# Delta heads: the 2x2 base of the block inverse made on VectorE from the gram, and the q-k products moved behind the levels

**Trace summary.** The page is one execution under the profiler, slowest core; times in us unless marked ns, Lnnn a source line. Parts: engine busy times, 40 slices in busy tenths (PEclk is TensorE's granted clock), DMA queues, the critical chain, the costliest instruction groups (busy, mean ns, idle before and its releaser), DMA issues. The chain is left out here.

```text
span 1970.8 us, 38928 instructions
## 1 busy us (share of the span) xinstructions
PE 1836.0 (93%) x16056; PEld 1323.0 (67%) x16056; DVE 1036.5 (53%) x2067; ACT 618.9 (31%) x1338; POOL 81.7 (4%) x59
## 2 busy tenths in 40 slices
PE   5999999999999999998888799979889899999997
PEld 2566666666666666544666687767776687888886
DVE  3567676767676776211135468774555792320101
ACT  2335344544444453202024243233332440100000
POOL 1000000001010110000000000010000000000000
PEclk7999999999999999998999899989999899999999
DMA  9131313111111112031311433231102223443434
GB/s 355 68 99 43 109 44 109 54 66 44 34 34 33 35 44 77 0 135 68 114 63 43 158 135 115 78 115 56 48 34 77 85 108 111 167 154 145 170 150 150
DMA packets 52237, 183.63 MB, mean 93 GB/s; under 512 B 5856, under 2 KB 9312, under 8 KB 51808
## 3 DMA queue, kind: packets, MB, share of 16 engines
q1 hardware_dynamic: 52064, 181.18, 25.5%
HBM read 179.06 MB, written 2.10 MB: 92 GB/s over the span
## 5 line engine op out<-in xcount | busy, mean ns | idle before, releaser
L878 PE MATMUL banks<-u,w_ring 128*128 128x512 f32 x768 | 367.6, 604 | 5.1 <-DVE u L711 5.1
L379 PE MATMUL banks<-u,w_ring 128*128 128x256 f32 x1056 | 250.9, 389 | 8.4 <-PEq L188 8.4
L379 PEld LDWEIGHTS banks<-u,w_ring 128*128 128x128 f32 x1056 | 199.3, 195 | 42.3 <-issue 17.5
L878 PEld LDWEIGHTS banks<-u,w_ring 128*128 128x128 f32 x768 | 138.3, 192 | 115.0 <-issue 103.5
L403 PE MATMUL banks<-u,w_ring 128*128 128x256 f32 x640 | 138.4, 379 | 0.5 <-PEq L188 0.5
L403 PEld LDWEIGHTS banks<-u,w_ring 128*128 128x128 f32 x640 | 121.5, 190 | 17.3 <-issue 0.8
L910 DVE SCALAR_TENSOR_TENSOR acc<-raw,hc,acc 128x512 f32<-128x512 f32 x128 | 107.8, 842 | 4.5
L3476 PE MATMUL banks<-gated,w_ring 128*128 128x512 f32 (+1 forms) x288 | 96.8, 498 | 1.8 <-PEq L188 1.8
L3476 PEld LDWEIGHTS banks<-gated,w_ring 128*128 128x128 f32 x288 | 54.6, 190 | 44.1 <-issue 40.8
L3476 PE MATMUL banks<-ffn,w_ring 128*128 128x256 f32 x352 | 77.9, 385 | 3.0 <-PEq L188 3.0
L3476 PEld LDWEIGHTS banks<-ffn,w_ring 128*128 128x128 f32 x352 | 68.0, 193 | 12.9 <-issue 3.3
(11 more groups left out here) (530 smaller groups left out, 3081.2 us busy)
## 6 DMA issues: line engine op xcount, KB each, us to landing
w_ring<-in_w SPq DMA_DIRECT2D x289, 512.0 KB, 5.5
gated<-in_ada SPq DMA_DIRECT2D x32, 512.0 KB, 4.6
h<-in_h SPq DMA_DIRECT2D x2, 2048.0 KB, 10.7
hold<-h SPq DMA_DIRECT2D x1, 1024.0 KB, 5.2
h<-hold SPq DMA_DIRECT2D x1, 1024.0 KB, 9.4
out<-u SPq DMA_DIRECT2D x8, 128.0 KB, 1.9
const_base<-in_const SPq DMA_DIRECT2D x1, 896.0 KB, 13.1
const_part<-in_const SPq DMA_DIRECT2D x1, 640.0 KB, 4.5
```

The source lines that it names most:

```text
L379: mm = self.nc.tensor.matmul(place, self.st.chunk(g % 2, slot)[:, P * k:P * k + P], self.src(k), start=(k == 0), stop=(k == KT - 1))
L878: mm = nc.tensor.matmul(self.places[m % len(self.places)][:, :], (st.slot(m) if g is None else st.chunk(g % 2, m))[:, P * k:P * k + P], u[ ...
```

**Timings so far.**

- time, median of 3 runs: 1971.18 us (1970.96 to 1972.32)
- profiled execution: 1972.61 us, its span 1970.8 us
- TensorE (PE) busy: 1836.0 us, 93%
- VectorE (DVE) busy: 1036.5 us, 53%
- ScalarE (ACT) busy: 618.9 us, 31%
- stretch 576 to 597 us (levels of a head): PE, DVE busy: 20.83 and 13.57 us of 21.00
- stretch 568 to 576 us (start of that head): PE, DVE busy: 8.00 and 7.59 us of 8.00

**Task.**

```python
gc = jnp.cumsum(ch(g.astype(F32)), axis=-1)
decay = jnp.exp(jnp.where(lower, gc[..., :, None] - gc[..., None, :], -jnp.inf))
kb = kc * bc[..., None]
a = jnp.where(strict, jnp.einsum('bhncd,bhnsd->bhncs', kb, kc) * decay, 0.0)
t_inv = lax.linalg.triangular_solve(eye + a, jnp.broadcast_to(eye, a.shape),
                                    left_side=True, lower=True, unit_diagonal=True)
u = jnp.einsum('bhncs,bhnse->bhnce', t_inv, vb)
w = jnp.einsum('bhncs,bhnsd->bhncd', t_inv, kb * jnp.exp(gc)[..., None])
qk = jnp.einsum('bhncd,bhnsd->bhncs', qc, kc) * decay
```

**Modification.** Ahead of each head's levels, VectorE makes the blocks of 2 without `a_t`: `cells` multiplies the gram's 64-wide diagonal blocks by the masks of the base, `weights` multiplies the exp of the log decay of each token by the beta of its neighbour (swapped by four small matmuls, `swap`), and `base` multiplies both and subtracts from the unit matrix. The four transposes of `a_t` and the masking of their results go. The waits of the first border and of the transposes of k and v are put anew, and VectorE's order at the end of a head is changed: two of the four `chain`, both outputs, then the base, then the last two `chain`. `prod` moves to another tile, and the four `qkd` products are made behind levels 1 to 4, one each. One projection tile's product moves from behind the transposed outputs to ahead of them (REST, 3 to 4).

```diff
@@ -160,7 +160,7 @@
-    SIZE = 60
+    SIZE = 66
     FIRST = 120
@@ -453,8 +453,8 @@
 OUT_BEGUN, OUT_GROUP, OUT_BANKS = 3, 5, (6, 7, 5, 0, 1, 2, 3, 4)
-NGC, BETA, BEND, NEG_EG, EG, GL = range(6)
-QUANT = 6
+NGC, BETA, BEND, NEG_EG, EG, GL, EA = range(7)
+QUANT = 7
 PER_HEAD = QUANT * 4 * TT
@@ -482,6 +482,7 @@
     x, e, r, lg, gx = (tmp[:, i, :] for i in range(5))
+    ea = tmp[:, 6, :]
     half_c = tmp[:, 5, 0:2 * KT]
@@ -614,6 +615,7 @@
             front.rows(pe, 3)
+            front.swap(pe)
             front.products(pe, DN_GROUP * KT - front.at)
@@ -649,6 +651,8 @@
             front.keep(act, link, 1)
+            act.wait_ge(s["g_ready"], 1)
+            link(nc.scalar.activation(ea, lg, ACT.Exp), s["e_ready"])
             act.wait_ge(s["ex"], 1)
@@ -732,14 +736,16 @@
             dve.wait_ge(s["sums"], 1)
+            dve.wait_ge(s["e_ready"], 2)
             for d in range(2):
                 link(put(BETA, r, d))
+                link(put(EA, ea, d))
             link(nc.vector.tensor_scalar(lg, sums[:, 0:P], -1.0, None, ALU.mult))
...
             front.conv(dve, link, 1)
-            dve.wait_ge(s["e_ready"], 4)
+            dve.wait_ge(s["e_ready"], 5)
             for d in range(2):
@@ -755,6 +761,10 @@
             front.silu(dve, link, 3)
+            front.cells(dve, link)
+            front.weights(dve, link)
+            front.base(dve, link, 0)
+            front.base(dve, link, 1)
             for c in range(4):
@@ -776,7 +786,7 @@
     LAST, SCAN, REST = 1, (((0, 2, 1, 1), (2, 2, 1, 2), (2, 2, 1, 2), (3, 3, 1, 0)), ((0, 2, 1, 1), (2, 2, 1, 1), (2, 2, 1, 1), (2, 3, 1, 0)),
-                           ((0, 2, 1, 1), (2, 2, 1, 2), (2, 2, 1, 2), (3, 3, 1, 0))), (2, 2, 3)
+                           ((0, 2, 1, 1), (2, 2, 1, 2), (2, 2, 1, 2), (3, 3, 1, 0))), (2, 2, 4)
     with ExitStack() as es:
@@ -805,7 +815,7 @@
         inv, invt_c = cells(acc[:, 0:2, :]), cells(acc[:, 2:4, :])
-        prod = dec[:, :, :].rearrange("p a x -> p (a x)").rearrange("p (d s t e) -> p d s t e", d=2, s=2, t=TT)
+        prod = spare[:, 0:2, :].rearrange("p a x -> p (a x)").rearrange("p (d s t e) -> p d s t e", d=2, s=2, t=TT)
         low = y[:, 2, :].rearrange("p (j t e) -> p j t e", j=2, t=TT)
@@ -825,8 +835,11 @@
         ms = sb("ms", [P, 2 * TT])
-        k_sq, k_inv, v_up = (sb(name, [P, TT]) for name in ("k_sq", "k_inv", "v_up"))
+        k_inv, v_up = (sb(name, [P, TT]) for name in ("k_inv", "v_up"))
         eps_of = [sb(f"o_eps{i}", [P, TT]) for i in range(2)]
+        pair_w = state[:, 1, 0:4 * TT].rearrange("p (d t j) -> p d t j", d=2, j=2)
+        base_masks = CS("lev_b0", 2 * LEVELS).rearrange("p (d n e) -> p d n e", d=2, e=P)[:, :, 0, 0:64]
+        pair_gram = qkd[:, 3, :].rearrange("p (d t e) -> p d t e", d=2, e=64)
@@ -842,12 +855,13 @@
         pairs = 2 * (LEVELS - 2)
-        COUNTS = {"a_done": 4 + pairs, "p_ready": pairs, "bc_done": pairs, "t_ready": pairs + 2, "t_turned": pairs + 2, "t_out": pairs,
+        COUNTS = {"a_done": pairs, "p_ready": pairs, "bc_done": pairs, "t_ready": pairs, "t_turned": pairs + 2, "t_out": pairs,
                   "turned": 3, "turned_out": 3, "off_sum": 1, "off_act": 1, "off_dve": 1, "whole_act": 1, "whole_dve": 1, "low_sum": 1,
...
                   "o_sum": 1, "o_sqd": 1, "o_mean": 1, "o_root": 1, "o_norm": 1, "o_turned": 2, "o_out": 2,
-                  "proj": 6, "raw_out": 4, "conv": 4, "tanh": 4, "silu": 4, "squared": 2, "ssum": 1, "mean": 1, "root": 1, "grams": 2, "kq_done": 2, "scal": 1, "rows": 4, "dec_ready": 4, "chained": 4, "gate_in": 2}
+                  "proj": 6, "raw_out": 4, "conv": 4, "tanh": 4, "silu": 4, "squared": 2, "ssum": 1, "mean": 1, "root": 1, "grams": 2, "kq_done": 2, "scal": 1, "rows": 4, "dec_ready": 4, "chained": 4, "gate_in": 2,
+                  "normed": 1, "swapped": 1, "based": 2}
@@ -928,11 +942,44 @@
                 dve.wait_ge(self.s["ssum"], self.up("ssum", 1))
-                link(nc.vector.tensor_scalar(k_sq[:, :], bank[2][:, 0:TT], 4 * EPS, None, ALU.add))
-                link(nc.vector.reciprocal(k_inv[:, :], k_sq[:, :]), self.s["mean"])
+                link(nc.vector.tensor_scalar(k_inv[:, :], bank[2][:, 0:TT], 4 * EPS, None, ALU.add))
+                link(nc.vector.reciprocal(k_inv[:, :], k_inv[:, :]), self.s["mean"])
                 link(nc.vector.tensor_scalar(self.o_eps[:, :], bank[2][:, TT:2 * TT], 4 * EPS, P * EPS, ALU.add, ALU.mult))
                 scaled = self.hs[:, 4 * TT * BETA:4 * TT * (BEND + 1)].rearrange("p (a t) -> p a t", t=TT)
-                link(nc.vector.tensor_tensor(scaled, scaled, k_inv[:, :].unsqueeze(1).to_broadcast([P, 8, TT]), ALU.mult))
+                link(nc.vector.tensor_tensor(scaled, scaled, k_inv[:, :].unsqueeze(1).to_broadcast([P, 8, TT]), ALU.mult), self.s["normed"])
+            def swap(self, pe):
+                pe.wait_ge(self.s["normed"], self.up("normed", 1))
+                for d in range(2):
+                    for hb in range(2):
+                        beta = self.hs[half(hb), 4 * TT * BETA:4 * TT * BETA + 4 * TT].rearrange("p (j d t) -> p d j t", j=2, d=2)[:, d]
+                        mm = nc.tensor.matmul(bank[2][half(hb), 16 + 8 * d:24 + 8 * d], C(f"lev_{'bf'[d]}0")[half(hb), half(hb)], beta,
+                                              start=True, stop=True)
+                mm.then_inc(self.s["swapped"], 1)
+            def cells(self, dve, link):
+                dve.wait_ge(self.s["kq_done"], self.up("kq_done", 1))
+                for hb in range(2):
+                    link(nc.vector.tensor_tensor(pair_gram[half(hb)],
+                                                 four(gram)[half(hb), :, half(hb)].unsqueeze(1).to_broadcast([64, 2, TT, 64]),
+                                                 base_masks[half(hb)].unsqueeze(2).to_broadcast([64, 2, TT, 64]), ALU.mult))
+            def weights(self, dve, link):
+                dve.wait_ge(self.s["swapped"], self.up("swapped", 1))
+                grown = self.hs[:, 4 * TT * EA:4 * TT * EA + 4 * TT].rearrange("p (j d t) -> p d t j", j=2, d=2)
+                link(nc.vector.tensor_tensor(pair_w, bank[2][:, 16:32].rearrange("p (d j t) -> p d t j", d=2, j=2), grown,
+                                             ALU.mult))
+            def base(self, dve, link, d):
+                mine = inv[:, d].rearrange("p (t j) e -> p t j e", j=2)
+                link(nc.vector.tensor_tensor(mine, pair_gram[:, 1 - d].unsqueeze(2).to_broadcast([P, TT, 2, 64]),
+                                             pair_w[:, d].unsqueeze(3).to_broadcast([P, TT, 2, 64]), ALU.mult))
+                link(nc.vector.tensor_tensor(inv[:, d], eye[:, :].unsqueeze(1).to_broadcast([P, 2 * TT, 64]), inv[:, d], ALU.subtract),
+                     self.s["based"])
@@ -1015,7 +1062,7 @@
-        front_names = ("proj raw_out conv tanh silu squared ssum mean root grams kq_done scal rows dec_ready chained "
+        front_names = ("proj raw_out conv tanh silu squared ssum mean root grams kq_done scal rows dec_ready chained normed swapped based "
                        "gate_in")
@@ -1116,33 +1163,35 @@
                     made.products(pe, KT // 2)
-                for c in (0, 2, 1, 3):
-                    if made:
-                        pe.wait_ge(s["chained"], made.up("chained", c + 1))
-                        pe.wait_ge(s["dec_ready"], made.up("dec_ready", 3 + c // 2 if c < 3 else 4))
-                        pe.wait_ge(s["o_out"], 2 * n)
-                    for t in range(TT):
-                        mm = nc.tensor.transpose(tile(bank[2 * (c % 2) + c // 2], t), tile(a_t[:, c, :], t), C("ident"))
-                    mm.then_inc(s["a_done"], 1)
                 if made:
...
                     pe.wait_ge(s["raw_out"], made.up("raw_out", 4))
-                    pe.wait_ge(s["silu"], made.up("silu", 2))
+                    pe.wait_ge(s["silu"], made.up("silu", 3))
+                    pe.wait_ge(s["gate_in"], made.up("gate_in", 1))
                 for t in range(TT):
...
                 mm.then_inc(s["turned"], 1)
-                if made:
-                    pe.wait_ge(s["silu"], made.up("silu", 4))
-                    pe.wait_ge(s["gate_in"], made.up("gate_in", 1))
                 for t in range(TT):
...
                 mm.then_inc(s["turned"], 1)
+                if made:
+                    pe.wait_ge(s["dec_ready"], made.up("dec_ready", 4))
+                    pe.wait_ge(s["o_out"], 2 * n)
+                def inverse_ready(lv, d):
+                    if lv:
+                        pe.wait_ge(s["t_ready"], due("t_ready", 2 * (lv - 1) + d + 1))
+                    elif made:
+                        pe.wait_ge(s["based"], made.up("based", d + 1))
...
-                    pe.wait_ge(s["t_ready"], due("t_ready", 2 * (lv - 1) + d + 1))
+                    inverse_ready(lv - 1, d)
+                    if lv == 1 and made:
+                        pe.wait_ge(s["chained"], made.up("chained", 3 + d))
```

(37 more changed lines are left out.)

**Estimate beforehand.** TensorE and VectorE were taken as both nearly always busy where heads change. About 0.6 us for each of seven passages, 4 us, plus about 1.5 to 2 us at the first head, made some 6 us: 1965.5 us, range 1956 to 1973 us.

**After the run.** Slower: a run takes 0.72% more time than it did.

The changed kernel takes 1986.33 us (median of 4 runs, 1986.01 to 1987.95) against 1971.65 us (4 runs): 1.0072 times the time before, 95% interval 1.006 to 1.0084, so 14.7 us slower. Its profiled span is 1986.2 us (before 1970.8).

A forecast was written before the change was run, and what follows sets the result against it.

The forecast's parts named there:

- Passage: From one head to the next, seven times: the first level product starts at about 573.7 instead of 575.76 us, 2.0 us gained.
- Four levels: Within each head's levels: a qkd product delays the update by about 0.35 us in each of four levels, 1.4 us lost.
- About 1.5 to 2 us gained at the first head: At the opening's hand-over to the first head: the same exchange as at the passages gains about 1.5 to 2 us.
- This rival: Levels: 0.69 us lost four times per head, 2.8 against 2.0 us gained; opening's end longer; about 1977 us; chance of slower 0.12.

**Why the prediction was wrong.**

A gain of some 6 us was forecast (1965.5 us), and the kernel became 14.7 us slower (1986.33 us). The main cause: the four q-k products that VectorE makes behind the second subtraction of levels 1 to 4 stand ahead of the next level's product, for which TensorE waits, and the first of them also collides with GpSimd. Without them the sixth head takes 87.38 us instead of 89.82 us, so they cost 2.44 us there, an estimated 19.5 us if it is so in all eight heads. Put alone into the kernel before they moved the end of the heads from 827.1 to 844.4 us, 17.3 us, about as much as the whole change did (841.9 us). And put 1.4 us earlier in the level, into idle time of VectorE, they cost 0.2 us per head.

- **"Passage: 2.0 us gained by each engine's count."** Right. The passage is the stretch from GpSimd's scaling of one head's output to the next head's levels. The first border comes 2.16 us and the first level product 1.97 us earlier, and the sixth head without the q-k products is 2.09 us shorter than before: 7 x 2.09 = 14.6 us gained, by estimate. The swap matmuls took 0.40 us, where 0.2 to 0.3 us were put down.
- **"Four levels: 1.4 us lost"** per head, from a delay of 0.35 us each. This step failed: the mechanism was right, the size was not, as it was 2.44 us. The last three products cost 0.36 to 0.40 us each (a level of 4.69 against 4.29 us), close to the estimate. The first cost 1.5 us (5.81 against 4.30 us), because its 0.69 us became 1.81 us: it started while GpSimd scaled v_t. With GpSimd made to wait it took 0.69 us and the head 1.11 us less. The row of GpSimd's scaling stood in the trace of before, 578.63 to 580.53 us, right across the place of the new product, and wasn't read. The price stood there too: a convolution step of VectorE with two SBUF inputs, 0.75 us alone, took 2.40 us where it started 0.03 us behind the start of a GpSimd scaling of 1.90 us (lines below). The Trainium skill states that VectorE and GpSimd share a pair of SBUF ports, locked for a whole instruction, and names as VectorE's side operations with two SBUF inputs against a GpSimd operation that reads SBUF ("SBUF — State Buffer", SBUF: two separate sides). The traces agree: 1.81 us for two SBUF inputs, 0.69 us for one SBUF and one PSUM input beside the same operation.
- **"About 1.5 to 2 us gained at the first head, whose opening has the same exchange."** This step failed too, in its sign. Before, VectorE made two of the `chain` operations early in the opening; now they stand behind the base, which waits 2.98 us for the swapped weights. TensorE waits 7.05 us at the end (2.52 us before) and starts the head at half its clock, and the first border comes at 110.08 instead of 105.63 us, 4.45 us later. With the two operations put ahead of that wait it came at 105.88 us. Of the 4.45 us 3.3 are VectorE's order, and 1.2 us arise further ahead in the opening, where kernels with the same opening lie up to 2.7 us apart. An exchange that is even within the heads was taken to be even where the queues are filled otherwise. The term also left out the first head's own four levels, whose loss the prediction had counted for the other seven.
- **"VectorE's chain costs its whole 0.69 us four times, 2.8 against 2.0 us, and the opening's base lengthens its end: about 1977 us."** This rival, for which the chance of a slower kernel was 0.12, named both places. Its 2.8 us per head lies near the 2.44 us by luck: three of the products cost 0.36 to 0.40 us and not 0.69 us, and the first cost 1.5 us through a collision that it didn't have. It was still 9 us short, as it put next to nothing on the opening and had no idle times of TensorE.

GpSimd's scaling of the output and the two convolution steps beside it and behind it, of 2.40 and 0.75 us, in the kernel before:

```profile
557.48 1.90 POOL L1070 TENSOR_TENSOR h<-h,ms 128x1024 f32<-128x1024 f32 x1
557.51 3.19 DVE L910 SCALAR_TENSOR_TENSOR acc<-raw,hc,acc 128x512 f32<-128x512 f32 x2
```

The sum, an estimate from the sixth head: 19.5 - 14.6 + 4.45 (opening) = 9.35 us of the 14.8 us by which the heads end later. With the 17.3 us measured for the products put alone it is 7.15 us. A further 3.2 us is the second head, whose idle times with no releaser (1.40 and 1.84 us) were absent in the kernel in which only the opening's order was changed. The remaining 2.3 us, or 4.5 us by the other sum, aren't settled; the last head has such an idle time of 3.46 us where it had 1.71 us before.

The new base itself did not pay without the products' move: with the products where they had been, TensorE waited 2.1 us for VectorE, its clock fell to half behind that, and the kernel was 1.0113 times the time before.

**What to carry to other kernels.**

Work moved off one stretch has to go where its engine is idle, and in a loop that two engines share that is a place within the round, not the end of the round: the same 0.69 us operation cost 0.4 us behind the second subtraction and nearly nothing between the two (levels of 4.33 us, against 4.29 us before). Before placing a VectorE operation with two SBUF inputs, read what GpSimd does at that time. Where a change makes TensorE arrive earlier at a wait, the wait itself can cost more than its length: with the new base alone the clock fell to half behind a wait of 2.1 us in five heads of seven.

**What the runs showed of the hardware.**

- A VectorE multiplication with two SBUF inputs, 0.69 us alone, took 1.81 us when it started 0.63 us into a GpSimd operation of 1.89 us; it ended 0.55 us behind GpSimd's end. When it started first, it took 0.69 us, and GpSimd's operation took 1.96 instead of 1.90 us. A VectorE convolution step (two SBUF inputs, 0.75 us alone) that started 0.03 us into a GpSimd operation of 1.90 us took 2.40 us and ended 0.53 us behind it.
- In the kernel with the new base alone, TensorE's granted clock fell to 0.50 behind an idle time of 2.1 us within the levels in five of seven heads, and stayed full in the other two on the same code.
- In the levels, where TensorE runs many short matmuls, it has idle times with no releaser of 1 to 3.7 us in some heads and none in others, and which heads have them differs between kernels with the same code there. From 84 to 850 us the eight traces have 17 of over 1 us, and each ended 1.3 to 1.6 us behind the landing of a 16 KB packet of the queue that the profile names "instruction". That TensorE waits for its instructions there is argued from this, not shown; no run here changed the instruction stream alone.
